# First FFN convolution tap of the first token group, moved from ScalarE to VectorE

**Trace summary.** How to read it: one execution, slowest core, us unless ns; L and a number is a source line. 1 busy time by engine, 2 the same in 40 slices (tenths; PEclk the granted TensorE clock), 3 DMA queues, 4 the chain that set the end, 5 groups by cost and what they waited for, 6 DMA issues and landing times.

```text
span 2841.8 us, 39325 instructions
## 1 busy us (share of the span) xinstructions
PE 2610.8 (92%) x15720; PEld 2235.7 (79%) x15720; DVE 1551.5 (55%) x2304; ACT 1170.6 (41%) x1847; POOL 1207.4 (42%) x1029
## 2 busy tenths in 40 slices
PE   7989999999999999999998865898889988999997
PEld 7989887888897798899887743454667668999997
DVE  2342575332574586635676449866984455543345
ACT  2111354343443344545444442342565744332333
POOL 2212455444465743434656543222222325454454
PEclk9999999999999999999999977899999998999998
DMA  3101222223222222121342213243211122222222
GB/s 130 38 31 46 89 85 86 97 85 101 90 83 93 82 73 77 64 79 62 100 133 76 83 58 97 94 134 113 89 45 60 58 81 95 69 94 92 82 90 82
DMA packets 96097, 235.45 MB, mean 83 GB/s; under 512 B 10442, under 2 KB 31498, under 8 KB 95530
## 3 DMA queue, kind: packets, MB, share of 16 engines
q1 hardware_dynamic: 85344, 210.95, 23.3%
q10 hardware_dynamic: 10570, 21.97, 2.1%
HBM read 219.43 MB, written 13.45 MB: 82 GB/s over the span
## 4 chain that ended last, share of the span: by engine, by line
PE 69%; DVE 15%; ACT 5%; issue 4%; DMA 3%; SPq 2%; POOL 1%; ACTq 0%; DVEq 0%; POOLq 0%
PE PS L628 20%; PE PS L631 20%; PE PS L629 20%; DVE SC L2085 3%; DMA RAW<-in_slabs 2%; POOL WL L1475 1%; DVE m8b L2087 1%; PE PS L819 1%; DVE cvB L1767 1%; PE PS L888 1%; PE PS L800 1%; PE PS L840 1%; SPq L580 1%; DVE m8a L2087 1%; PE PS L872 1%
## 5 line engine op out<-in xcount | busy, mean ns | idle before, releaser
L1475 POOL TENSOR_TENSOR WL<-RAW,WH 128x1024 fp32r<-128x1024 f32 (+2 forms) x400 | 889.8, 2225 | 1512.5 <-ACT WH L1040 1511.9
L628 PE MATMUL PS<-XH,WH 128*128 128x272 f32 (+2 forms) x3312 | 1065.4, 332 | 39.9 <-DVE XL L1689 13.6
L629 PE MATMUL PS<-XL,WH 128*128 128x272 f32 (+2 forms) x3312 | 1048.0, 327 | 0.0
L631 PE MATMUL PS<-XH,WL 128*128 128x272 f32 (+2 forms) x3312 | 876.5, 327 | 0.0
L628 PEld LDWEIGHTS PS<-XH,WH 128*128 128x128 f32 x3312 | 632.8, 191 | 105.5 <-issue 42.5
L1040 ACT ACTIVATE WH<-RAW 128x1024 fp32r<-128x1024 f32 (+2 forms) x400 | 389.0, 973 | 703.6 <-DMA RAW<-in_slabs 684.7
L629 PEld LDWEIGHTS PS<-XL,WH 128*128 128x128 f32 x3312 | 632.6, 191 | 40.3 <-issue 1.0
L631 PEld LDWEIGHTS PS<-XH,WL 128*128 128x128 f32 x3312 | 563.2, 191 | 42.1
L628 PE MATMUL PS<-HH,WH 128*128 128x272 f32 (+1 forms) x880 | 265.2, 316 | 15.2 <-DVE HL L1879 13.8
L629 PE MATMUL PS<-HL,WH 128*128 128x272 f32 (+1 forms) x880 | 262.2, 312 | 0.0
L631 PE MATMUL PS<-HH,WL 128*128 128x272 f32 (+1 forms) x880 | 217.4, 312 | 0.0
(11 more groups left out here) (289 smaller groups left out, 3309.2 us busy)
## 6 DMA issues: line engine op xcount, KB each, us to landing
RAW<-in_slabs SPq DMA_DIRECT2D x272, 512.0 KB, 3.4
RAW<-in_slabs SPq DMA_DIRECT2D x96, 384.0 KB, 3.0
RAW<-in_slabs SPq DMA_DIRECT2D x32, 256.0 KB, 2.6
KP<-in_ck SPq DMA_DIRECT2D x32, 256.0 KB, 3.3
VP<-in_cv SPq DMA_DIRECT2D x32, 256.0 KB, 2.9
xb_rows<-spill ACTq DMA_DIRECT2D x8, 272.0 KB, 4.4
Z<-xb_rows ACTq DMA_DIRECT2D x1, 2176.0 KB, 10.6
out_o_y<-Z ACTq DMA_DIRECT2D x4, 544.0 KB, 2.8
```

The costliest lines, as they stand in the source:

```text
L628: pe.matmul(o, WH[n % 3][:, k, :], hi(k)[:, c], start=first, stop=False)
L629: pe.matmul(o, WH[n % 3][:, k, :], lo(k)[:, c], start=False, stop=False)
L631: mm = pe.matmul(o, WL[n % 3][:, k, :], hi(k)[:, c], start=False, stop=last)
L1475: pool.tensor_tensor(WL[n % 3][:, 0:kc, :], RAW[n % 3][:, 0:kc, :], WH[n % 3][:, 0:kc, :].bitcast(F32), ALU.subtract).then_inc(w_lo, 1)
```

**Timings so far.**

| what | value |
|---|---|
| median of 3 runs | 2843.43 us (2839.47 to 2843.76) |
| the profiled execution's own time | 2843.47 us |
| its span in the trace | 2841.8 us |
| PE busy | 2610.8 us (92%) |
| DVE busy | 1551.5 us (55%) |
| ACT busy | 1170.6 us (41%) |
| POOL busy | 1207.4 us (42%) |
| chain that ended last | PE 69%, DVE 15%, ACT 5%, issue 4%, DMA 3% |

**Task.**

```python
def causal_dwconv(ext, w):
    t = ext.shape[1] - (CONV_W - 1)
    out = ext[:, CONV_W - 1:] * w[CONV_W - 1]
    for j in range(CONV_W - 1):
        out = out + ext[:, j:j + t] * w[j]
    return out

def conv_ffn(x, hist, w_up, conv_w, conv_b, w_down):
    hu = x @ w_up
    ext = jnp.concatenate([hist, hu], axis=1)
    hc = causal_dwconv(ext, conv_w) + conv_b
    y = (jax.nn.silu(hc[..., :D_FF]) * hc[..., D_FF:]) @ w_down
    return y, ext[:, -(CONV_W - 1):]
```

**Change tried.** In both passes of group A the middle tap with the bias is computed by VectorE from the copied rows `ext`, as group B already did, in place of ScalarE's second activation from PSUM. The slot is freed after the copy. ScalarE's wait for the previous product (`hmul`) ahead of the tap goes, and so does its wait for the parameters. The tap semaphore is counted per slab over all four passes.

```diff
@@ ScalarE, ffn @@
-                if gr == GA:
-                    act.wait_ge(fpar_in, 48 if layer else 32)
                 for n, nb, c0 in blocks:
...
                             for dst, src_ in zip(group_parts(ext[j], gr, HIST), slot_parts(s)):
                                 ins = act.activation(dst, src_, ACT.Copy)
-                            if gr == GA:
-                                act.wait_ge(hmul, FC * pz + c)
-                                ins = act.activation(cv[j][:, 0:HALF], slot(s), ACT.Identity,
-                                                     scale=fpar[:, 2 * c + j, 2:3], bias=fpar[:, 2 * c + j, 3:4])
                             ins.then_inc(evac_done[s % 2], 1)
@@ VectorE, ffn @@
                             taps_w = [fpar[:, local, t:t + 1] for t in range(4)]
-                            if gr == GB:
-                                first_tap(ext[j], cv[j][:, 0:w], w, taps_w, tap, 6 * FC * layer + 2 * FC + 2 * local + 1)
-                            other_taps(ext[j], cv[j][:, 0:w], w, taps_w, tap,
-                                       6 * FC * layer + (local + 1 if gr == GA else 2 * FC + 2 * local + 2), conv_done)
+                            first_tap(ext[j], cv[j][:, 0:w], w, taps_w, tap, 2 * u + 1)
+                            other_taps(ext[j], cv[j][:, 0:w], w, taps_w, tap, 2 * u + 2, conv_done)
```

**After the run.** About level: a run takes 0.26% more time than it did.

The changed kernel took 2847.33 us in the median of 9 runs (2844.86 to 2853.6), the kernel before 2842.25 us beside it (9 runs, 2837.1 to 2846.23): a ratio of 1.0026, 95% interval 1.0016 to 1.0037. The ratio is taken over all runs and not from the two medians, which lie 5.1 us or 0.18% apart; it stands for 7.4 us (4.5 to 10.5). The kernel is slower.

A forecast was written before the change was run, and what follows sets the result against it. The prediction counted only stages where VectorE or ScalarE ends the waits, with pass 2 deciding. Its terms, 1.5 + 6 + 2.5 - 4.5 - 1, were given as about 4 us more (0.15%): 2847 us, between 2837 and 2856.

The forecast's parts named there:

- VectorE pays 0.57 us on some eleven slabs of the top-256 stage, 6 us: Pass 2, 1970 to 2130 us: VectorE's top-256 rounds lead the chain, so each added tap costs 0.57 us, 6 us lost.
- Another 2 to 3 us are lost between 1700 and 1970 us by the added taps: Pass 2, the rounds before the 1970 to 2130 us stretch: four or five slabs lose another 2 to 3 us.
- ScalarE's tap lies on the chain beside the index dots and after 2130 us, and most of it, 4.5 us, comes back: Pass 2: ScalarE's tap holds 2.9 us of chain beside the index dots, 3.1 us after 2130 us; 4.5 us returns.
- The tap costs 0.57 us of VectorE: Group A's 88 slabs: one tensor_scalar of 512 columns each, estimated at 0.57 us from group B's 0.62 us for 560.
- The start of pass 0 loses 1.5 us: Pass 0, 385 to 450 us: layer norm and taps put VectorE on the chain; three slabs more cost about 1.5 us.
- Freeing the slot earlier lets TensorE run ahead, 1 us: Slots freed without the wait for the product let TensorE run ahead where VectorE is late: about 1 us gained.

**Why the prediction was right on the side, and where its sum was not.**

The forecast was 4 us slower, 2847 us (its terms add up to 4.5 us). Measured: 2847.33 us against 2842.25 us before, 5.1 us between the medians, a ratio of 1.0026 (1.0016 to 1.0037). The side and the size held, although the prediction gave "within 0.2%" a little more chance (0.43) than "slower" (0.37); the mechanism held only in part.

The main cause of the measured outcome is a collision in one stretch of pass 2 that the prediction did not see. It lies beside the index dots, the matmuls that score keys for the top-256 selection; ScalarE applies a relu and a weight to these scores and GpSimd adds them up. Without its tap, ScalarE reaches the dots 0.7 us sooner after its copy, GpSimd adds the scores sooner, and these additions now run when VectorE begins its two-input taps; each such tap takes 2.5 instead of 0.75 us. Such lengthening of VectorE's instructions under GpSimd's is called holding below: VectorE is held 11.1 us there instead of 2.8 us. Its relu of the sample scores ends 2.9 us later than before, TensorE, free 3.4 us sooner, waits 6.1 us for it, and the stage is 9.8 us longer (5.6 us together with the stage ahead of it, which is shorter). With GpSimd made to wait for VectorE's taps in the eight slabs beside the dots, and nothing else altered, the changed kernel took 2840.03 us, a ratio to before of 0.9999 (0.9989 to 1.0009): no loss is left that can be measured.

The loss needs VectorE's added work as well. With the tap computed on both engines there is no collision, TensorE waits 0.3 us for that relu, and yet the kernel took 2848.47 us, a ratio of 1.0030 (1.0021 to 1.0039), since ScalarE gives nothing back. An estimate from the ratios of these runs: the added work costs some 8.5 us, ScalarE's relief gives some 8.8 us back where GpSimd is made to wait, and the collision takes some 7.7 us of that away. The three terms give 1.1 us faster for the kernel with the tap on neither engine, and 0.9 us faster was measured; each is uncertain by 3 to 4 us. One run is left over: with the tap put back on ScalarE beside the dots alone, the wait on the relu was gone, but 2845.2 us, a ratio of 1.0012 (1.0003 to 1.0020), remained. That kernel lacks the relief beside the dots too, and how much of its loss this explains is open.

- *VectorE pays 0.57 us on some eleven slabs of the top-256 stage, 6 us.* Right: 1959 to 2134 us is 5.3 us longer, 4.7 us with the change in pass 2 alone, and 0.8 us shorter where the tap is left out altogether.
- *Another 2 to 3 us are lost between 1700 and 1970 us by the added taps.* Not found: from 1699 to 1959 us the changed kernel is 1.7 us shorter, and 1.1 us shorter with pass 2 alone changed. The loss in this part of pass 2 stands ahead of it, at 1653 to 1699 us, and comes from holding: 9.8 us with the change, 7.7 us with the tap left out altogether and only 2.4 us with the tap on both engines, so ScalarE's relief makes it, not VectorE's added work.
- *ScalarE's tap lies on the chain beside the index dots and after 2130 us, and most of it, 4.5 us, comes back.* This is the step that failed. After 2189 us it came back in full, 4.8 us where 3.1 us were counted. But beside the dots "ScalarE goes from the copy straight to its next job" was taken as pure gain, and the next job feeds GpSimd, whose additions collided with VectorE. With the tap on neither engine the kernel took 2840.34 us, ratio 0.9997 (0.9987 to 1.0006): with the collision in it, the relief is worth nothing that can be measured.
- *The tap costs 0.57 us of VectorE.* Right for a tap left alone (0.57 us in the mean), but 53 of the 88 began under a GpSimd instruction and took 1.53 us. In the bulk of pass 0 that cost no time: there VectorE worked 37.6 us more in 285 us and the stage stayed as long.
- *The start of pass 0 loses 1.5 us.* Open: four traces with the change there show 5 us, but with pass 0 alone changed the median moved by 0.7 us (-2.8 to +5.1).
- *Freeing the slot earlier lets TensorE run ahead, 1 us.* Not seen apart from the rest; no run isolated it.

So the forecast of 4 us was near partly by luck, because errors cancelled: the sum lacked a loss of 7 to 8 us beside the index dots, and counted 2.5 us of loss that isn't found and too little relief (4.5 us and 1 us, where the estimate above has 8.8 us).

**What to carry to other kernels.**

Taking work from an engine off the chain moves the start of everything behind it; look at which engine that work feeds, and what its earlier start will run into. VectorE and GpSimd are not independent in such a kernel: before a tap is moved to VectorE, read from the timeline how many of its instructions begin while GpSimd is busy, and price those at the rest of GpSimd's instruction. Where it matters, a wait that puts the longer GpSimd instruction behind the short VectorE ones can be worth more than the move: here 7 us, between 2847.33 and 2840.03 us.

**What the runs showed of the hardware.**

The hold was nearly without exception: of the two-input taps of group A that began under a GpSimd instruction with more than 0.3 us to go, 11 of 11 after the change were lengthened, to 1.64 us at the least against 0.75 us. Before the change it was 31 of 32; the other one began beside a GpSimd copy of two columns. The one-input tap with two per-partition scalars was held as well, 53 of 53, to 0.98 us at the least against 0.52 us. What a hold costs is the rest of the GpSimd instruction: after the change, the held one-input taps ended 0.28 to 0.29 us and the held two-input taps 0.54 to 0.55 us after the GpSimd instruction under which they began. VectorE's relu that reads PSUM, in contrast, took 0.73 us in the kernel with the additions ordered, with a GpSimd weight split running through all of it, and 0.74 us in the kernel before. The rows of VectorE and then GpSimd, additions ordered:

```profile
1689.38 0.73 DVE L2040 TENSOR_SCALAR ra<-PS,wrow 128x512 f32<-128x512 f32 x1
...
1689.20 2.36 POOL L1469 TENSOR_TENSOR WL<-RAW,WH 128x1024 fp32r<-128x1024 f32 x1
```

TensorE's clock fell with the wait. In the kernel after, 1689 to 1702.2 us, around the 6 us wait on the relu, the granted clock was 0.61 in the mean, and at full speed again behind it; the like stretch of the kernel before ran at 1.00 (columns as in the earlier trace rows, after and then before):

```profile
1689.00:1702.20 13.20, 7.12 (x31) 4.35 (x30) 13.04 (x20) 5.75 (x7) 7.62 (x5) 0.61 0.07 20
...
1690.00:1702.50 12.50, 11.67 (x61) 7.39 (x60) 10.39 (x19) 6.44 (x8) 8.77 (x7) 1.00 0.06 22
```

In the chain the matmuls behind the wait take 0.43 us each, at the lower level of 1.2 GHz, and 0.23 us once 2.4 GHz is granted:

```profile
1695.24 1.96 PE PS L769 x8
...
1698.04 0.43 PE PS L629
...
1701.02 0.43 PE PS L631
...
1704.80 0.23 PE PS L631
```
